# Moving the gate products and the FFN state terms to VectorE and the squared decay to ScalarE in a hybrid decoder layer

**Trace summary.** One profiled execution on the slowest core, in us unless ns is written; L12 is line 12 of the kernel. 1 busy time (PEld: TensorE's weight loads), 2 busy tenths in 40 slices (PEclk: granted clock), 3 DMA queues, 4 the chain that ended last, 5 costly groups with the idle time before them and its releaser, 6 DMA issues.

```text
span 791.5 us, 11495 instructions; the slowest of 8 cores (785.0 to 791.5 us)
## 1 busy us (share of the span) xinstructions
PE 726.0 (92%) x3690; PEld 361.5 (46%) x3690; DVE 507.3 (64%) x760; ACT 370.7 (47%) x617; POOL 301.6 (38%) x316
## 2 busy tenths in 40 slices
PE   1778796897889999999999999999999999999995
PEld 1335342443444455555555555555555444444442
DVE  2346959686878888878878888888877042222222
ACT  3369674866565555555555555555554021101111
POOL 6046437554556545345344334344346011000000
PEclk9999898999979999999999999999999999999998
DMA  9979259562997315550551341241235833332321
GB/s 197 144 213 196 73 143 223 102 159 67 180 208 195 111 49 80 80 81 2 79 81 15 41 54 19 36 54 22 32 54 88 195 132 134 107 107 106 107 81 53
DMA packets 77212, 81.14 MB, mean 103 GB/s; under 512 B 31712, under 2 KB 61792, under 8 KB 77152
## 3 DMA queue, kind: packets, MB, share of 16 engines
q1 hardware_dynamic: 41424, 55.99, 25.6%
q0 software_dynamic: 35728, 24.42, 22.9%
HBM read 78.66 MB, written 19.32 MB: 124 GB/s over the span
## 4 chain that ended last, share of the span: by engine, by line
PE 77%; DVE 6%; DMA 5%; issue 5%; ACT 3%; POOL 2%; DVEq 0%; POOLq 0%; ACTq 0%; SPq 0%
PE ps L884 33%; PE ps L940 22%; PE ps L878 10%; PE ps L862 7%; PE ps L813 4%; DMA sb_arena<-w_in 4%; DVE sb_arena L1249 3%; ACT sb_arena L961 3%; POOL sb_arena L625 1%; DVE sb_arena L1231 1%; DVE sb_arena L1197 1%; DMA sb_xa<-xp 1%; ACT L961 1%; DMA sb_vecs<-vecs 1%; POOL sb_H L595 1%
## 5 line engine op out<-in xcount | busy, mean ns | idle before, releaser
L1329 DVE SCALAR_TENSOR_TENSOR sb_arena<-ps,sb_vecs,sb_arena 128x832 f32<-128x832 f32 (+4 forms) x384 | 284.5, 772 | 63.8 <-ACT sb_arena L961 53.7
L884 PE MATMUL ps<-sb_H,sb_xa 128*128 128x418 bf16 (+1 forms) x1536 | 274.6, 339 | 0.3 <-issue 0.3
L961 ACT ACTIVATE sb_arena<-ps,sb_vecs 128x832 f32<-128x832 f32 (+6 forms) x184 | 162.4, 892 | 167.5 <-PE ps L884 136.3
L884 PEld LDWEIGHTS ps<-sb_H,sb_xa 128*128 128x128 bf16 x1536 | 150.2, 98 | 122.8 <-issue 0.7
L650 POOL TENSOR_TENSOR sb_arena<-sb_arena 128x832 bf16<-128x832 f32 (+1 forms) x72 | 125.1, 1738 | 192.0 <-ACT sb_arena L961 156.6
L961 ACT ACTIVATE sb_arena<-sb_arena 128x832 f32<-128x832 f32 (+5 forms) x126 | 102.8, 831 | 184.7 <-DVE sb_arena L1384 157.2
L813 PE MATMUL ps<-sb_H,sb_arena 128*128 128x448 bf16 (+4 forms) x480 | 100.1, 372 | 9.2 <-ACT sb_arena L961 6.0
L562 POOL TENSOR_SCALAR sb_stats<-sb_stats 128x1 f32<-128x1 f32 x51 | 15.8, 311 | 228.1 <-ACT sb_arena L961 226.7
L878 PE MATMUL ps<-sb_H,sb_xa 128*128 128x512 bf16 x384 | 86.6, 379 | 0.0
L1384 DVE TENSOR_TENSOR sb_arena<-ps,sb_arena 128x1024 f32<-128x1024 f32 x17 | 20.8, 1223 | 92.3 <-PE ps L940 92.3
L940 PE MATMUL ps<-sb_arena 128*128 128x512 bf16 x340 | 78.9, 379 | 0.0
(11 more groups left out here) (84 smaller groups left out, 527.2 us busy)
## 6 DMA issues: line engine op xcount, KB each, us to landing
sb_xa<-ffn_up POOLq DMA_DIRECT2D x24, 512.0 KB, 7.9
x1s<-sb_arena SPq DMA_DIRECT2D x17, 512.0 KB, 5.4
sb_arena<-x1s SPq DMA_DIRECT2D x17, 512.0 KB, 4.2
y<-sb_arena SPq DMA_DIRECT2D x17, 512.0 KB, 2.9
sb_xa<-xp SPq DMA_DIRECT2D x16, 512.0 KB, 7.5
sb_arena<-xp SPq DMA_DIRECT2D x16, 512.0 KB, 5.0
sb_arena<-ffn_down POOLq DMA_DIRECT2D x5, 512.0 KB, 11.1
sb_arena<-w_in POOLq DMA_DIRECT2D x2, 1024.0 KB, 26.5
```

The costliest lines, as they stand in the source:

```text
L884: ins = e.matmul(bk[:, SLOT_AT + n0 * i:SLOT_AT + n0 * i + UP_N[i]], lhsT=wt[:, kc, :], rhs=H[:, kc, c0 + n0 * i:c0 + n0 * i + UP_N[i]], s ...
L961: return e.activation(out=out, in_=in_, func=func, **kw)
L1329: e.scalar_tensor_tensor(out=o_, in0=i_, scalar=vcol(V_FCW, a * 48 + ch), in1=o_, op0=ALU.mult, op1=ALU.add).then_inc(s["v_ut"], 1)
```

**Old kernel.**

| what | value |
|---|---|
| median of 3 runs (range) | 794.09 us (792.08 to 794.17) |
| profiled execution, its own time | 793.03 us |
| its span on the slowest core | 791.5 us (785.0 to 791.5 over the cores) |
| TensorE busy | 726.0 us, 92% |
| VectorE busy | 507.3 us, 64% |
| ScalarE busy | 370.7 us, 47% |
| GpSimd busy | 301.6 us, 38% |
| TensorE busy from 142 to 189 us | 40.42 of 47.00 us |
| TensorE busy from 189 to 230 us | 34.39 of 41.00 us |
| TensorE busy from 270 to 460 us | 189.67 of 190.00 us |
| one FFN tap on VectorE, up to 832 columns, mean of all forms | 772 ns |

**Task.**

```python
def rg_lru(x, h0, wa, ba, wx, bx, lam):
    r = jax.nn.sigmoid(einsum(xh, wa) + ba)
    i = jax.nn.sigmoid(einsum(xh, wx) + bx)
    log_a = -LRU_C * r * jax.nn.softplus(-lam)
    a = jnp.exp(log_a)
    mult = jnp.sqrt(-jnp.expm1(2.0 * log_a))
    bterm = mult * (i * x)
    # h[t] = a[t] * h[t-1] + bterm[t]

def layer(x, lru_buf, h0, pool_buf, ffn_buf, start, ...):
    h = rmsnorm(x, norm1_g)
    z = h @ w_in                                # zx | zg | zp
    xc, new_lru_buf = causal_dwconv(zx, lru_buf, lru_conv_w, lru_conv_b)
    hl, h_last = rg_lru(xc, h0, ...)
    lru_out = hl * jax.nn.gelu(zg)              # the gate product
    pool_out, new_pool_buf = pool_mixer(zp, pool_buf, ...)
    x = x + concat([lru_out, pool_out]) @ w_out
    h2 = rmsnorm(x, norm2_g)
    u = h2 @ ffn_up
    uc, new_ffn_buf = causal_dwconv(u, ffn_buf, ffn_conv_w, ffn_conv_b)
    x = x + (jax.nn.gelu(uc[..., :D_FF]) * uc[..., D_FF:]) @ ffn_down
```

**Change tried.** The gate product (the function mix on GpSimd) becomes part of the recurrence on VectorE, behind each pair of scans. The four FFN state operations go from the end of GpSimd's passes to VectorE, behind the f1 step of the last pass, and their input is loaded one pass sooner. The squared decay is no longer a product on GpSimd but a second exponential on ScalarE with a doubled scale, and the four roots follow the decay directly, ahead of the first norm square.

```diff
@@ SyncE
-                    if k == NSEG - 1:
+                    if k == NSEG - 2:
                         q.wait_ge(s["v_n1xn"], NTILES)
...
@@ GpSimd
-                def mix(k, c):
...
-                    e.tensor_tensor(out=H[:, c, col:col + L], in0=a2[c][:, 0:L], in1=gz[c][:, 0:L], op=ALU.mult).then_inc(s["p_mix"], 1)
...
-                def state_terms():
...
-                def squares(k):
...
-                        e.tensor_tensor(out=a2[c][:, 0:L], in0=tr[c][:, 0:L], in1=tr[c][:, 0:L], op=ALU.mult).then_inc(s["p_a2"], 1)
...
-                        for c in range(4):
-                            mix(k - 1, c)
-                    squares(k)
...
-                for c in range(4):
-                    mix(NSEG - 1, c)
-                state_terms()
@@ ScalarE
                 def decay(k):
+
                     L = seg_len(k)
+                    q.wait_ge(s["v_der"], 3)
                     for c in range(4):
                         q.wait_ge(s["a_tanh"], 8 * k + 2 * c + 2)
+                        if k > 0:
+                            q.wait_ge(s["v_mix"], 4 * (k - 1) + c + 1)
+                            q.wait_ge(s["v_oh"], 4 * (k - 1) + c + 1)
+                        else:
+
+                            q.wait_ge(s["p_tree"], 6)
+                        act(a2[c][:, 0:L], tr[c][:, 0:L], AF.Exp, scale=dcol(D_H2C, c), bias=dcol(D_H2C, c)).then_inc(s["a_exp"], 1)
                         act(tr[c][:, 0:L], tr[c][:, 0:L], AF.Exp, scale=dcol(D_HC, c), bias=dcol(D_HC, c)).then_inc(s["a_exp"], 1)
...
                     for c in range(4):
-                        q.wait_ge(s["p_a2"], 4 * k + c + 1)
+                        q.wait_ge(s["a_exp"], 8 * k + 2 * c + 1)
                         act(a2[c][:, 0:L], a2[c][:, 0:L], AF.Sqrt, scale=-1.0, bias=1.0).then_inc(s["a_sqrt"], 1)
...
                     decay(k)
+                    root(k)
                     n2_sq(o[0])
-                    root(k)
                     n2_sq(o[1])
@@ VectorE, in recurrence(k, c2) behind the scans
+                    for c in c2:
+
+                        q.wait_ge(s["pe_win"], 12 * (k + 1) + (4 if k + 1 < NSEG else 0))
+                        q.wait_ge(s["p_gap"], 1)
+                        q.wait_ge(s["a_gz"], 4 * k + c + 1)
+                        col = seg_col(k)
+                        e.tensor_tensor(out=H[:, c, col:col + L], in0=a2[c][:, 0:L], in1=gz[c][:, 0:L], op=ALU.mult).then_inc(s["v_mix"], 1)
...
+                def state_terms():
...
+                    e.tensor_tensor(out=hc_tmp, in0=hc[:, :, :, 1], in1=w1, op=ALU.mult).then_inc(s["v_hc"], 1)
...
                         recurrence(k - 1, (2, 3))
                         f1(k)
+                        if k == NSEG - 1:
+                            state_terms()
```

More of the change, by code:

```diff
@@ L22 @@
 V_CW, V_CB, V_BA, V_BX, V_LAM, V_PS, V_FCW, V_FCB, NV = 0, 16, 20, 24, 28, 32, 36, 180, 228
-D_HBA, D_HBX, D_HC = 0, 4, 8
+D_HBA, D_HBX, D_HC, D_H2C = 0, 4, 8, 12
 P0 = 384
@@ L116 @@
     "a_uid", "a_ge", "a_ysq",
-    "v_zero", "v_der", "v_pw", "v_n1xn", "v_zxs", "v_tap", "v_stap", "v_fixs", "v_fix", "v_xcb", "v_f1", "v_f", "v_fs", "v_scan",
+    "v_zero", "v_der", "v_pw", "v_n1xn", "v_zxs", "v_tap", "v_stap", "v_fixs", "v_fix", "v_xcb", "v_f1", "v_f", "v_fs", "v_scan", "v_mix", "v_hc",
     "v_oh", "v_x1", "v_n2xn", "v_ut", "v_yadd", "v_yst",
-    "p_set", "p_half", "p_n1r", "p_n2r", "p_yr", "p_gap", "p_zh", "p_a2", "p_mix", "p_olc", "p_hc", "p_gm", "p_tree",
+    "p_set", "p_half", "p_n1r", "p_n2r", "p_yr", "p_gap", "p_zh", "p_olc", "p_gm", "p_tree",
 )
@@ L297, in build_program @@
         stats = sb("stats", [128, 168])
-        der = sb("der", [128, 12])
+        der = sb("der", [128, 16])
         mhalf = sb("mhalf", [128, 1])
@@ L651, in gate_mult @@
                                     op=ALU.mult).then_inc(s["p_gm"], 1)
-                def squares(k):
-                    L = seg_len(k)
-                    for c in range(4):
[L656 to L660, removed]
-                        e.tensor_tensor(out=a2[c][:, 0:L], in0=tr[c][:, 0:L], in1=tr[c][:, 0:L], op=ALU.mult).then_inc(s["p_a2"], 1)
                 for k in range(NSEG):
@@ L857, in w_out_mm @@
                     q.wait_ge(s["a_pout"], 4 * k + 4)
-                    q.wait_ge(s["p_mix"], 4 * k + 4)
+                    q.wait_ge(s["v_mix"], 4 * k + 4)
                     for half in range(2):
@@ L1014, in gz_out @@
                     if k > 0:
-                        q.wait_ge(s["p_mix"], 4 * (k - 1) + c + 1)
+                        q.wait_ge(s["v_mix"], 4 * (k - 1) + c + 1)
                     act(gz[c][:, 0:L], bank_of(("win", k, 8 + c))[:, 0:L], AF.Gelu_apprx_tanh).then_inc(s["a_gz"], 1)
@@ L1164, in _ @@
                 e.tensor_scalar(out=der[:, 8:12], in0=stats[:, 160:164], scalar1=-4.0, scalar2=None, op0=ALU.mult).then_inc(s["v_der"], 1)
+                e.tensor_scalar(out=der[:, 12:16], in0=stats[:, 160:164], scalar1=-8.0, scalar2=None, op0=ALU.mult).then_inc(s["v_der"], 1)
                 def n1_xn(j):
@@ L1234, in recurrence @@
                         q.wait_ge(s["v_f"], 4 * k + c + 1)
+                        q.wait_ge(s["a_exp"], 8 * k + 2 * c + 2)
                         if k == 0:
@@ L1254, in recurrence @@
                         e.tensor_copy(out=oh[:, c, 0:1], in_=a2[c][:, Lp - 1:Lp]).then_inc(s["v_oh"], 1)
+                    for c in c2:
[5 more added lines that the diff above has]
+                def state_terms():
+                    q.wait_ge(s["in_stffn"], 16)
+                    q.wait_ge(s["p_tree"], 6 * NSEG)
+                    w0 = vecs[:, V_FCW:V_FCW + 48].unsqueeze(2).to_broadcast([128, 48, NS])
+                    w1 = vecs[:, V_FCW + 48:V_FCW + 96].unsqueeze(2).to_broadcast([128, 48, NS])
+                    e.tensor_tensor(out=hc_tmp, in0=hc[:, :, :, 1], in1=w1, op=ALU.mult).then_inc(s["v_hc"], 1)
+                    e.tensor_tensor(out=hc[:, :, :, 0], in0=hc[:, :, :, 0], in1=w0, op=ALU.mult).then_inc(s["v_hc"], 1)
+                    q.wait_ge(s["v_hc"], 2)
+                    e.tensor_tensor(out=hc[:, :, :, 0], in0=hc[:, :, :, 0], in1=hc_tmp, op=ALU.add).then_inc(s["v_hc"], 1)
+                    e.tensor_tensor(out=hc[:, :, :, 1], in0=hc[:, :, :, 1], in1=w0, op=ALU.mult).then_inc(s["v_hc"], 1)
                 def pool_fix():
@@ L1369, in _ @@
                 n2_xn(o[0])
-                q.wait_ge(s["p_hc"], 4)
+                q.wait_ge(s["v_hc"], 4)
                 up_first(0)
```

**After the run.** Slower: a run takes 1.5% more time than it did.

The changed kernel took 804.35 us (median of 4 runs, 803.28 to 807.45), the kernel before, beside it, 793.09 us (791.67 to 794.17): a ratio of 1.0149, 95% interval 1.0114 to 1.0185. It is slower by 1.5%.

What follows compares the result with a forecast made beforehand. It held no engine saturated in the five mixing passes, the matrix engine waiting on a ScalarE, VectorE and GpSimd chain, then binding the FFN. 3 + 3 + 1 + 3.5 - 5, about 5, was taken as +2.9: 797 us, range 788.5 to 803.

Steps and rivals of the forecast that it cites:

- The gain, 5 us from shorter scans and products: Output projections of four passes: gate products on VectorE, about 0.5 us each, save about 1.3 us net a pass.
- The loss of 3 us in pass 0: ScalarE ends pass 0's chain; four more exponentials of 512 columns ahead of its next convolution cost about 3 us.
- The loss by the late norm square: Later passes: first norm square 2 to 4 us later; following steps lose about 3 us in pass 3, 1 in pass 1.
- The end of the passes, about 2 us beyond that pass's gain: Last four products stand ahead of the first FFN taps, which the matrix engine awaits; entered in the sum as 3.5 us.
- State terms in idle time: The FFN state operations moved to VectorE were said to fall into idle time; no cost was put on them.
- Taking 2.9 us of the sum: Whole kernel: losses less gain came to about 5 us, cut to +2.9 us because some would meet slack.

**Why the prediction was right in direction and wrong in size.**

**The main cause.** Slower was right, and so was the kind of cause, a norm square that comes too late; its size was not. The kernel lost 11.3 us because ScalarE puts the first norm square of a pass behind two additions at once, four more exponentials (eight in 5.32 us, where four took 2.71) and, by the new order, a table load (1.28 us) and four roots. The square ends 12.1 us after the start of the output projection in pass 1 instead of 6.2, and normalisation, transposes, third square and the next pass's taps follow. With the order alone put back the kernel took 792.65 us, with the squared decay alone put back on GpSimd 793.97 us, with both put back 787.03 us, against 791.14 us before in the same runs. Counted from the kernel with both put back, either one costs 6 to 7 us and both cost 16.5, 13 by their plain sum; the rest of the change gives about 5 us back, so that 11.3 are left and either one alone almost vanishes. The 3.5 us beyond the sum are no clearer than their interval, though in pass 1 the timelines show such an excess: the taps come 1.0 us late by the exponentials, 1.1 us by the order and 4.8 us by both.

**The gain, 5 us from shorter scans and products.** Right in size: a product of 448 columns took 0.58 us on VectorE, near the 0.5 us put down, and from the taps of a pass to the next output projection about 6 us came back over the passes (2.0, 3.0 and 1.1 us by the eight cores' medians), and the scan that took 2.02 us takes 1.16. With the products alone moved, the fourth output projection starts 6.8 us sooner than before (219.4 against 226.2 us).

**The loss of 3 us in pass 0.** Too large: the first output projection starts at 99.4 us against 99.2 before. With the squared decay on GpSimd and the products on VectorE it starts at 97.3 to 97.7, and with the exponentials kept and only the order put back at 99.1, so the exponentials cost 1.4 to 2.1 us there and the gain covered them.

**The loss by the late norm square, "about 3 us in pass 3, 1 us in pass 1".** This is the step that failed. It took 2.60 us of idle time ahead of the square to be there in all the later passes, and put the square at 2 to 4 us late and the loss at 4 us. The loss measured 4.8 us in pass 1, 2.6 us in pass 2, for which nothing was set down, and 4.3 us in pass 3, 11.7 us in all. But the row with the 2.60 us is of pass 4 and of core 5; on six of the eight cores the square waited 1.0 us there. In the kernel before, the square had no idle time ahead of it in pass 1 and 0.21 us in pass 2, on all eight cores. There the added work came through in full: 2.6 us of exponentials, 1.28 us of table load and 1.9 us of roots (five operations in 2.92 us, less the square's 1.04) are 5.8 us, and the square came 5.9 and 5.5 us later in passes 1 and 2. In passes 3 and 4, where most cores had 1.0 to 1.7 us idle, it came 4.6 and 4.2 us later. Pass 1 has four tiles like pass 3 and the same wait of the third square for a transposing DMA, so there was no ground to give it a third. In pass 2 there is no such third square, but ScalarE itself is full up to the next pass's first operations, which start 7.7 us later on core 1 (166.64 against 158.97 us); 5.4 us of that were there at the start of the output projection, 2.3 us came in pass 2.

**The end of the passes, about 2 us beyond that pass's gain.** Also too small: 4.7 us were lost from the fourth output projection to the first FFN taps, where the sum had 3.5. The 2 us put down for VectorE were near: with both of ScalarE's additions undone 1.9 us were lost there (21.5 against 19.6 us). The other 2.8 us came with ScalarE's part, the late square of this pass, for which nothing was set down. And a cost was left out: on core 1 the matrix engine waits 5.01 us instead of 0.36 (5.0 to 5.4 us over the cores), and its next matmuls run at half clock, four in 1.86 us instead of 1.02.

**State terms in idle time.** Not wholly idle, and still better than that. With both of ScalarE's additions undone, the first norm square of pass 4 ends 7.5 us after the start of the output projection with the state terms on VectorE, 6.1 us with them left on GpSimd. But left on GpSimd they slow VectorE's last products, and with the products on VectorE but the state terms and their load as before the kernel took 791.55 us, with them moved as in the change 787.03.

**Taking 2.9 us of the sum, since "some of this meets slack".** The wrong way round: the terms add up to 5.5 us, and nearly half was struck off for slack without naming a row that shows it. Slack ahead of an operation is used up by the first lateness; two that fall on the same operation must be added before the slack is taken off. By the measured terms, 16.4 us lost between output projection and taps and about 6 us gained behind it, some 10 us are left, and the last output projection does start 10.2 us later.

The Trainium skill, page "ScalarE: Activation LUTs", section "What ACT_TABLE_LOAD costs", gives 1283 ns for a load and about 1380 ns more for a drain. The trace agrees with the first, 1.28 us each time; the second is not to be seen here: exponentials run from 153.97 for 5.32 us, the load starts at 159.30 and the first root at 160.60 us.

**What to carry to other kernels.**

Work that goes to an engine with idle time must be read against the operation that stands behind it in program order, and in each pass by itself: the 2.60 us of idle time ahead of the square stood in the last pass, and in passes 1 and 2 there were 0 and 0.21 us. What idle time there is, is slack once, not once for each addition; so when two moves fall ahead of the same operation, sum their lateness first and take the slack off after. Test them as four corners, and count from the corner with neither: here undoing either one came out close to the kernel before (1.0015 and 1.0031) and the pair cost 1.5%, in the main because the rest of the change gains 0.6% (0.9941) that hides most of a single cost. Work taken off GpSimd can be worth more for what runs beside it than for its own place: with the products on VectorE beside them, state terms that stood on no path cost 4.5 us (791.55 against 787.03 us).

**What the runs showed of the hardware.**

VectorE slows beside GpSimd's elementwise work only in some operations. Two products of 320 columns took 3.48 us beside the state terms on GpSimd against 0.89 us without them, a normalisation 2.51 against 1.28. But eight FFN taps took 8.80 us on core 1 in the kernel before, with all four GpSimd state terms (247.77 to 254.18 us) beside them, and 8.80 us in the changed kernel with none of them; a tap has one of its two tensors in PSUM, the others have both in SBUF. The Trainium skill, page "GPSIMD Engine Reference", section "1. Specifications", says that GpSimd shares SBUF interfaces with VectorE and contends, among others, with its instructions that have two SBUF inputs; the trace agrees, with these numbers.

The matrix engine's clock fell after a wait at the end of the passes. Stretches of core 1 of the kernel after: the FFN matmuls ahead of its wait of 5.01 us, then the matmuls directly behind it; columns are us of the stretch, busy time (instructions) of PE, PEld, DVE, ACT and POOL, granted clock, DMA share, GB/s.

```profile
245.00:256.50 11.50, 11.50 (x66) 6.26 (x64) 9.47 (x16) 4.76 (x9) 3.18 (x6) 1.00 0.54 134
261.70:265.50 3.80, 3.80 (x10) 1.29 (x11) 3.59 (x4) 2.93 (x3) 1.59 (x1) 0.50 0.57 143
265.50:271.50 6.00, 6.00 (x25) 2.59 (x24) 3.60 (x4) 1.92 (x3) 0.83 (x3) 0.84 0.22 87
```

The granted clock is 1.00 (2.4 GHz) before the wait and 0.50 (1.2 GHz) behind it. With the wait at 1.68 us (squared decay and order put back) four such matmuls took 1.02 us, at 6.24 us (the gate products alone moved) 1.86 us.
